# A chunked state scan: the value part summed by PE in the step's bank, its eviction on ACT, decay and sum as one DVE operation a chunk

## The chip, the core and the metric

The kernel runs on one core of a Trainium2 chip. The metric is the device time of one launch in microseconds, on that core. PE is the matmul engine, PEld its weight loads, DVE the vector engine, ACT the scalar engine, POOL the GpSimd engine, SP the engine whose queue issues most transfers.

## What is computed

The reference is one trunk layer over 128 context tokens and 512 latent tokens of width 1024. The change touches one part of it, the bidirectional RWKV-7 time mixing with 8 heads of 64. In each direction each head carries a 64x64 state:

```
def step(state, inp):
    r_t, k_t, v_t, w_t, kk_t, b_t = inp
    sa = einsum('bhvk,bhk->bhv', state, -kk_t)
    state = state * w_t + sa[..., None] * b_t[..., None, :] + v_t[..., None] * k_t[..., None, :]
    return state, einsum('bhvk,bhk->bhv', state, r_t)
```

Latent scans start from the given state, context scans from zero; the two directions are summed. Before it stand the modulation, a norm and the input projection; behind it a norm per head, the convolution's output, the output projection and a mixture of 32 experts of which each token uses two.

## The kernel before

The scan is computed in chunks of 64 tokens. Five units of 16 chunks each are worked off: units 0 to 3 hold two pairs of heads over the 512 latent tokens in one direction and are done in 8 steps of 2 chunks; unit 4, the last, holds all pairs and directions of the 128 context tokens in 2 steps of 8 chunks. A chunk holds a pair of heads, one in each half of the partitions.

For each unit there is a preparation, which has been spread out over the scan of the units ahead of it: the shifts (ACT scales at L811, DVE adds at L950), two low-rank projections on PE (lora, L1162) with sigmoids on ACT (L821), square (L830), the scan of log decays on DVE (L958), norm (PE L1171, DVE L966, ACT L839 and L840), exponentials (ACT L846, L847), kn, kp, ar, bk on DVE; then the Gram matrices (PE L1184, evicted by DVE at L1010), bonus, a scaling on POOL, transposes (PE L1196, evicted by ACT at L854 and L856), mv (below), and the inverse of a triangular matrix. The last is done on DVE (inv0 to inv4, L1057 and L1059) in 32-wide blocks that go out and come back over DRAM (udiag at L736 and L745, winv at L749 and L754), are copied into place by ACT (place, L863), and joined by three rounds of small matmuls on PE (place L1225, merge_y L1228, merge_z L1231), whose sums ACT (L868) and DVE (L1067, L1074) take.

`mv` is, for all 16 chunks and both heads, the product of a masked Gram block with the values (PE L1206, 32 matmuls a unit into banks 0 to 3); ACT copies it to the lower half of SAV (L876). A matmul of fp32 shows as two instructions in the trace.

A step g of the scan has four events:

- X: PE multiplies AR with the state ST into banks 6 and 7 (L1248); DVE adds mv's rows of SAV and writes XS (L1091, one instruction a head).
- T: PE multiplies the inverse in GM with XS into the same banks (L1257); ACT copies the result over mv's rows of SAV (L884). DVE multiplies the state with the chunk's decay PC into SP_ (L1101).
- S: PE multiplies BKT with SAV into bank 5 (L1266); DVE adds SP_ and writes the new state (L1107).
- Y: PE sums the output in bank 4 (L1280, L1284); DVE adds it to ysum (L1124 and, in the last unit, L1116 and L1118).

X of the next step waits for the new state (semaphore state_ready). The order of all events on each engine is fixed: PLACES holds for every event five numbers, one for each queue (PE, ACT, DVE, SP, POOL); `order` sorts the events by unit plus place, for X, T, S and Y by unit plus (step plus place) over the number of steps. Each engine works its list in that order, and where it has nothing to do for an event it goes on. In ACT's list the T of step 3 stands behind shift_r and shift_k of a coming unit, that of step 4 behind shift_v and lora_w, that of step 6 behind exp, that of step 7 behind place. Every ACT, DVE or POOL instruction is followed by a wait of its engine for its own semaphore.

When the last unit is done, PE transposes the final states (L1290), ACT copies them (L892, L894), and the output stage follows (from L1387), then the routing and the experts, whose weights stream in behind it (L1374).

Of the kernel before, what the change touches and what calls it, by code (L numbers as in the profile page):

```python
# [14 lines left out]
ALU = mybir.AluOpType  # L15
# [3 lines left out]
P = 128  # L19
# [3 lines left out]
T = TP + TS  # L23
# [3 lines left out]
C = 64  # L27
# [53 lines left out]
def build(nc, ins, consts, pos, outs):  # L81
    ctx = ExitStack()
    with ctx:
        def sem(name):
            return ctx.enter_context(nc.semaphore(name))
# [499 lines left out]
        def halves(u):  # L585
# [8 lines left out]
        FILL = ["ar", "bk", "gram0", "gram1", "gram2", "gram3", "invload", "bonus", "scale", "turn_bk", "turn_v", "mv"]  # L594
# [17 lines left out]
            "mv": (0.456, 0.472, 0.800, 0.398, 0.435),  # L612
# [7 lines left out]
            "merge_y": (0.961, 0.886, 0.925, 1.053, 0.979),  # L620
# [12 lines left out]
            "X": (0.238, 0.396, -0.015, 0.869, 0.501),  # L633
# [9 lines left out]
        def order(engine):  # L643
# [20 lines left out]
            if engine == "dve":  # L664
# [8 lines left out]
                "turn_v": [(f"v{q}", q) for q in range(4)], "mv": [(f"m{q}", q) for q in range(4)],  # L673
# [9 lines left out]
        def read_count(u, use):  # L683

            return READ[u, use]
# [13 lines left out]
        def wait_filled(eng, u, use):  # L699
            eng.wait_ge(s_summed, FILLED[u, use])  # L700
# [10 lines left out]
        s_X, s_XS, s_SA, s_SAS = sem("x_summed"), sem("x_taken"), sem("removals_summed"), sem("removals_taken")  # L711
        s_S, s_ST, s_Y, s_YS = sem("state_summed"), sem("state_ready"), sem("y_summed"), sem("y_added")
# [60 lines left out]
        def act_mix(chain):  # L773
            act = nc.scalar
            for ev, u, i in order("act"):
# [96 lines left out]
                elif ev == "mv":  # L872
                    for q in range(4):
                        wait_filled(act, u, f"m{q}")
                        h, g0 = q // 2, 8 * (q % 2)
                        chain.announce(nc.scalar.activation(  # L876
                            SAV[b][0:64, g0:g0 + 8, C * h:C * h + C],
                            psum[BANK[f"m{q}"]][0:64, :].rearrange("p (n c) -> p n c", c=C), ACT.Copy),
                            s_read[BANK[f"m{q}"]], read_count(u, f"m{q}"))
                elif ev == "T":  # L880
                    g, n = step_at(u, i), len(chunks(u, i))
                    act.wait_ge(s_SA, g + 1)
                    for h in range(2):
                        ins_ = nc.scalar.activation(SAV[b][0:64, i::steps(u), C * h:C * h + C],  # L884
                                                    psum[6 + h][0:64, 0:n * C].rearrange("p (n c) -> p n c", c=C),
                                                    ACT.Copy)
                        if h == 0:
                            chain(ins_)
                    chain.announce(ins_, s_SAS, g + 1)
                elif ev == "final":  # L890
                    act.wait_ge(s_fin, 1)
                    chain(nc.scalar.activation(SL[0:64, 0:4], psum[6][0:64, :].rearrange("p (a b) -> p a b", b=P),  # L892
                                               ACT.Copy))
                    chain.announce(nc.scalar.activation(SL[0:64, 4:8], psum[7][0:64, :].rearrange("p (a b) -> p a b", b=P),  # L894
                                                      ACT.Copy), s_finc, 1)

        def dve_mix(chain):
# [7 lines left out]
            for ev, u, i in order("dve"):  # L905
# [158 lines left out]
                elif ev == "merge_y":  # L1064
                    for h in range(2):
                        wait_filled(dve, u, f"y{h}")
                        chain.announce(nc.vector.tensor_copy(  # L1067
                            Y1[32:64, 16 * h:16 * h + 16, :],
                            psum[BANK[f"y{h}"]][32:64, :].rearrange("p (n t) -> p n t", t=32)),
                            s_read[BANK[f"y{h}"]], read_count(u, f"y{h}"))  # L1070
                elif ev == "merge_z":
                    for h in range(2):
                        wait_filled(dve, u, f"z{h}")
                        chain.announce(nc.vector.tensor_copy(  # L1074
                            GM[b][0:32, 16 * h:16 * h + 16, 32:64],
                            psum[BANK[f"z{h}"]][0:32, :].rearrange("p (n t) -> p n t", t=32)),
                            s_read[BANK[f"z{h}"]], read_count(u, f"z{h}"))
                elif ev == "X":
# [10 lines left out]
                    dve.wait_ge(s_X, g + 1)  # L1089
                    for h in range(2):  # L1090
                        ins_ = nc.vector.tensor_tensor(  # L1091
                            XS[0:64, 8 * C * h:8 * C * h + n * C].rearrange("p (n c) -> p n c", c=C),
                            psum[6 + h][0:64, 0:n * C].rearrange("p (n c) -> p n c", c=C),
                            SAV[b][0:64, i::steps(u), C * h:C * h + C], ALU.add)
                        if h == 0:
                            chain(ins_)
                    chain.announce(ins_, s_XS, g + 1)
                elif ev == "T":
                    n = len(chunks(u, i))
                    pc = PC[b][:, i::steps(u)].unsqueeze(2).broadcast_to([P, n, C])  # L1100
                    chain(nc.vector.tensor_tensor(SP_[:, 0:n], ST[:, i % 2, 0:n], pc, ALU.mult))  # L1101
                elif ev == "S":
                    g, n = step_at(u, i), len(chunks(u, i))
                    dve.wait_ge(s_S, g + 1)
                    if g:
                        dve.wait_ge(s_Y, g)
                    chain.announce(nc.vector.tensor_tensor(  # L1107
                        ST[:, (i + 1) % 2, 0:n], psum[5][:, 0:n * C].rearrange("p (n c) -> p n c", c=C), SP_[:, 0:n],
                        ALU.add), s_ST, g + u + 2)
# [28 lines left out]
        def pe_mix():  # L1138
            pe = nc.tensor
            for ev, u, i in order("pe"):  # L1140
# [57 lines left out]
                elif ev == "mv":  # L1198

                    for q in range(4):  # L1200
                        wait_read(pe, u, f"v{q}")
                    for q in range(4):
                        wait_free(pe, u, f"m{q}")
                        for n in range(8):
                            gc_, h = 8 * (q % 2) + n, q // 2
                            mm = nc.tensor.matmul(psum[BANK[f"m{q}"]][0:64, n * C:(n + 1) * C],  # L1206
                                                  GM[b][64:128, GC * h + gc_, 0:C],
                                                  SAV[b][64:128, gc_, C * h:C * h + C], start=True, stop=True)
                        mm.then_inc(s_summed, 1)
# [24 lines left out]
                elif ev == "X":  # L1234
# [4 lines left out]
                    pe.wait_ge(s_ST, g + u + 1)  # L1239
                    if i == 0:  # L1240
                        for use in ("z0", "z1", "m2", "m3"):
                            wait_read(pe, u, use)
                    if g:
                        pe.wait_ge(s_SAS, g)
                    for k, gc_ in enumerate(chunks(u, i)):
                        for h in range(2):
# [997 lines left out]
```

## Time and profile before

| | us |
|---|---|
| three runs, median (lowest to highest) | 1381.35 (1379.21 to 1381.46) |
| the profiled execution | 1384.91 |
| its span | 1383.1 |
| PE busy | 1004.3 |
| DVE busy | 616.1 |
| ACT busy | 303.9 |
| first X to the last state sum | 364.3 to 713.2 |

The profile is one execution. Times in it are microseconds from its start, durations marked mean are nanoseconds. The granted clock is a share of PE's full speed; PE's busy time counts pipelined matmuls, and their ends are modelled.

### The profile page before, as it was taken

What the parts mean: (1) busy time and instruction counts of PE and PEld (TensorE: products, weight loads), DVE (VectorE), ACT (ScalarE), POOL (GpSimd) and SP (SyncE); (2) the same over time, 40 slices, a digit from 0 to 9 for tenths busy, and PEclk for the clock granted to TensorE, in tenths of its full rate; (3) what the DMA queues carried; (4) which work ended last, traced back from release to release, by engine and by line L of the source; (5) the groups of instructions that cost most, each with busy time, mean ns of one, the idle gap of its engine ahead of it and who ended that gap; (6) DMA issues with size and microseconds to landing.
All of it is one profiled execution on the core that took longest, in us unless ns stands there. A gap on an engine that the chain in (4) does not pass through costs nothing. (4 is left out here: it accounts for less than half of the span.)

```text
span 1383.1 us, 15924 instructions
## 1 busy us (share of the span) xinstructions
PE 1004.3 (73%) x6111; PEld 616.2 (45%) x6111; DVE 616.1 (45%) x1276; ACT 303.9 (22%) x517; POOL 99.3 (7%) x82
## 2 busy tenths in 40 slices
PE   1699988985686778768675699605978888788820
PEld 1355555663565646667663345502323333343310
DVE  2318997455666776877424233260111111111125
ACT  2320000416153352732115311001100010011001
POOL 0000000010000101001000000041111111011131
PEclk9799999998665757556577798756999999999975
DMA  9825421110001111011409011145999999665543
GB/s 339 301 105 228 159 78 56 31 23 9 10 22 16 24 16 24 1 17 24 155 12 365 40 46 46 46 185 192 409 419 420 419 415 416 246 235 204 209 140 137
DMA packets 81415, 215.79 MB, mean 156 GB/s; under 512 B 48406, under 2 KB 48784, under 8 KB 64448
## 3 DMA queue, kind: packets, MB, share of 16 engines
q1 hardware_dynamic: 71040, 196.13, 37.7%
q0 software_dynamic: 7520, 10.63, 2.2%
q10 hardware_dynamic: 2783, 8.06, 1.6%
q8 instruction: 47, 0.77, 0.2%
q14 instruction: 25, 0.20, 0.0%
HBM read 206.96 MB, written 22.51 MB: 166 GB/s over the span
## 5 line engine op out<-in xcount | busy, mean ns | idle before, releaser
L522 PE MATMUL bank<-arena 128*128 128x320 f32 x704 | 200.7, 445 | 14.3 <-DVE arena L414 6.1
L522 PEld LDWEIGHTS bank<-arena 128*128 128x128 f32 x704 | 135.3, 194 | 81.4 <-issue 29.9
L1968 PE MATMUL bank<-arena 128*64 128x512 f32 x512 | 128.8, 661 | 29.4 <-DMA arena<-in_expert_w_up 28.4
L922 DVE SCALAR_TENSOR_TENSOR arena<-arena 128x655 f32<-128x655 f32 x116 | 104.6, 902 | 4.6 <-DVE arena L922 0.2
L1968 PEld LDWEIGHTS bank<-arena 128*64 128x64 f32 x512 | 44.3, 152 | 113.1 <-issue 111.7
L1449 PE MATMUL bank<-arena 128*128 128x512 f32 x160 | 78.7, 655 | 11.6 <-issue 11.6
L2049 DVE TENSOR_TENSOR arena<-arena,bank 128x256 f32<-128x256 f32 x16 | 6.7, 422 | 154.7 <-ACT arena L2023 154.7
L1885 PE MATMUL bank<-arena 128*128 128x512 f32 x128 | 61.9, 640 | 12.9 <-DMA arena<-in_expert_w_up 7.2
L1990 PE MATMUL bank<-arena 128*64 128x512 f32 x256 | 60.2, 613 | 9.8 <-DVE arena L2052 9.8
L884 ACT ACTIVATE arena<-bank 64x128 f32<-64x128 f32 (+1 forms) x68 | 19.9, 292 | 171.6 <-PE bank L1257 170.3
L1449 PEld LDWEIGHTS bank<-arena 128*128 128x128 f32 x160 | 33.4, 212 | 54.2 <-issue 54.2
L1248 PE MATMUL bank<-arena 64*64 64x64 f32 x320 | 24.5, 291 | 43.4 <-DVE arena L1107 35.7
L1135 POOL TENSOR_TENSOR arena<-arena 128x2048 f32<-128x2048 f32 x5 | 18.0, 3609 | 437.6 <-PE bank L1184 437.6
L1257 PE MATMUL bank<-arena 64*64 64x64 f32 x320 | 37.0, 284 | 14.4 <-DVE arena L1091 14.4
L1954 PE MATMUL bank<-arena 128*128 128x128 f32 x128 | 19.3, 296 | 36.6 <-DMA arena<-tokens_for_experts,arena 36.6
L1885 PEld LDWEIGHTS bank<-arena 128*128 128x128 f32 x128 | 25.5, 204 | 44.2 <-issue 39.9
L1257 PEld LDWEIGHTS bank<-arena 64*64 64x64 f32 x320 | 31.2, 189 | 27.6 <-DVE arena L1091 17.2
L1059 DVE TENSOR_TENSOR arena<-arena 128x56 f32<-128x56 f32 (+22 forms) x155 | 40.7, 263 | 5.3
L1057 DVE TENSOR_TENSOR arena<-arena 128x56 f32<-128x56 f32 (+22 forms) x155 | 40.5, 261 | 5.3
L1248 PEld LDWEIGHTS bank<-arena 64*64 64x64 f32 x320 | 18.6, 188 | 47.6 <-DVE arena L1107 38.7
L1954 PEld LDWEIGHTS bank<-arena 128*128 128x128 f32 x128 | 16.1, 195 | 49.1 <-issue 49.1
L1225 PE MATMUL bank<-arena 32*32 32x32 f32 x320 | 18.1, 236 | 26.5 <-ACT arena L863 26.5
(287 smaller groups left out, 1527.4 us busy)
## 6 DMA issues: line engine op xcount, KB each, us to landing
arena<-in_expert_w_gate SPq DMA_DIRECT2D x40, 1024.0 KB, 16.3
arena<-in_expert_w_up SPq DMA_DIRECT2D x40, 1024.0 KB, 22.3
arena<-in_expert_w_down SPq DMA_DIRECT2D x40, 1024.0 KB, 20.3
arena<-in_ada_w SPq DMA_DIRECT2D x12, 2048.0 KB, 10.2
arena<-in_w_in SPq DMA_DIRECT2D x22, 512.0 KB, 3.6
arena<-expert_rows SPq DMA_DIRECT2D x10, 512.0 KB, 8.4
arena<-in_x_sample SPq DMA_DIRECT2D x8, 512.0 KB, 7.6
arena<-in_w_out SPq DMA_DIRECT2D x1, 4096.0 KB, 14.8
```

The source lines that it names most:

```text
L522: mm = nc.tensor.matmul(psum[4 + 2 * (n % 2) + half][:, 0:HALF], wring[:, n % NWIN, k], hT[:, k, half * HALF:(half + 1) * HALF], start=(k ...
L884: ins_ = nc.scalar.activation(SAV[b][0:64, i::steps(u), C * h:C * h + C], psum[6 + h][0:64, 0:n * C].rearrange("p (n c) -> p n c", c=C), A ...
L922: chain(nc.vector.scalar_tensor_tensor(acc, src, w, acc, ALU.mult, ALU.add))
L1057: chain(nc.vector.tensor_tensor(tmp, UL[:, 0:t, t:t + 1].broadcast_to(w), WI[:, t:t + 1, j0:16].broadcast_to(w), ALU.mult))
L1059: ins_ = nc.vector.tensor_tensor(WI[:, 0:t, j0:16], WI[:, 0:t, j0:16], tmp, ALU.add)
L1248: mm = nc.tensor.matmul(psum[6 + h][0:64, k * C:(k + 1) * C], AR[b][r, gc_, 0:C], ST[r, i % 2, k, :], start=True, stop=True)
L1257: mm = nc.tensor.matmul(psum[6 + h][0:64, k * C:(k + 1) * C], GM[b][0:64, GC * h + gc_, 0:C], XS[0:64, at:at + C], start=True, stop=True)
L1449: mm = nc.tensor.matmul(psum[2 * (i % 2) + n][:, :], lhs, wout[:, c, n * 512:(n + 1) * 512], start=(c == 0), stop=(c == 7))
L1885: mm = nc.tensor.matmul(psum[2 + s][:, :], xeT[:, s, c], gu[:, :, c, :], start=(c == 0), stop=(c == KD - 1))
L1954: mm = nc.tensor.transpose(psum[c // 4][:, (c % 4) * P:(c % 4 + 1) * P], xe[:, n % NG, c::KD], ident)
L1968: mm = nc.tensor.matmul(psum[2 + n % 2][r, :], xeT[:, n % 2, c, r], gu[:, :, c, :], start=(c == 0), stop=(c == KD - 1))
L1990: mm = nc.tensor.matmul(psum[5 + h][r, :], hidT[:, n % 2, c, r], wd[:, c, h * 512:(h + 1) * 512], start=(c == 0), stop=(c == 1))
```

## The change

`mv` and its ACT copies go. In each step PE now first multiplies the Gram blocks of the step's chunks with their values into banks 6 and 7 (4 matmuls, in the last unit 16), increments a new semaphore, waits for it and for the state, and accumulates AR times the state onto it. ACT copies the sum to XS; XS no longer reads SAV. X has a place in ACT's list: 0.300, so it comes right ahead of T in each step, behind the same other events as T, with bk between the two in step 7. The decay product on DVE goes; in S, DVE runs one scalar_tensor_tensor a chunk (state times a per-partition decay plus the bank), two a step, in the last unit eight. The copies of merge_y and merge_z go from DVE to ACT, and merge_y's place on ACT from 0.886 to 0.930, behind T of step 7. PE's X of step 0 waits for the reads of the transposed values where it waited for mv's.

```diff
-        FILL = ["ar", "bk", "gram0", "gram1", "gram2", "gram3", "invload", "bonus", "scale", "turn_bk", "turn_v", "mv"]
+        FILL = ["ar", "bk", "gram0", "gram1", "gram2", "gram3", "invload", "bonus", "scale", "turn_bk", "turn_v"]
...
-            "mv": (0.456, 0.472, 0.800, 0.398, 0.435),
-            "merge_y": (0.961, 0.886, 0.925, 1.053, 0.979),
+            "merge_y": (0.961, 0.930, 0.925, 1.053, 0.979),
-            "X": (0.238, 0.396, -0.015, 0.869, 0.501),
+            "X": (0.238, 0.300, -0.015, 0.869, 0.501),
...
@@ def act_mix
-                elif ev == "mv":
-                    for q in range(4):
-                        wait_filled(act, u, f"m{q}")
...
+                elif ev in ("merge_y", "merge_z"):
+                    name = ev[-1]
+                    for h in range(2):
+                        wait_filled(act, u, f"{name}{h}")
+                        rows_ = slice(32, 64) if name == "y" else slice(0, 32)
+                        dst = (Y1[32:64, 16 * h:16 * h + 16, :] if name == "y"
+                               else GM[b][0:32, 16 * h:16 * h + 16, 32:64])
+                        chain.announce(nc.scalar.activation(
+                            dst, psum[BANK[f"{name}{h}"]][rows_, :].rearrange("p (n t) -> p n t", t=32), ACT.Copy),
+                            s_read[BANK[f"{name}{h}"]], read_count(u, f"{name}{h}"))
+                elif ev == "X":
+                    g, n = step_at(u, i), len(chunks(u, i))
+                    act.wait_ge(s_X, g + 1)
+                    for h in range(2):
+                        ins_ = nc.scalar.activation(
+                            XS[0:64, 8 * C * h:8 * C * h + n * C], psum[6 + h][0:64, 0:n * C], ACT.Copy)
+                        if h == 0:
+                            chain(ins_)
+                    chain.announce(ins_, s_XS, g + 1)
@@ def dve_mix
-                elif ev == "merge_y":
...
-                elif ev == "merge_z":
...
                 elif ev == "X":
...
-                    dve.wait_ge(s_X, g + 1)
-                    for h in range(2):
-                        ins_ = nc.vector.tensor_tensor(
-                            XS[0:64, 8 * C * h:8 * C * h + n * C].rearrange("p (n c) -> p n c", c=C),
-                            psum[6 + h][0:64, 0:n * C].rearrange("p (n c) -> p n c", c=C),
-                            SAV[b][0:64, i::steps(u), C * h:C * h + C], ALU.add)
...
-                elif ev == "T":
-                    n = len(chunks(u, i))
-                    pc = PC[b][:, i::steps(u)].unsqueeze(2).broadcast_to([P, n, C])
-                    chain(nc.vector.tensor_tensor(SP_[:, 0:n], ST[:, i % 2, 0:n], pc, ALU.mult))
                 elif ev == "S":
                     g, n = step_at(u, i), len(chunks(u, i))
                     dve.wait_ge(s_S, g + 1)
                     if g:
                         dve.wait_ge(s_Y, g)
-                    chain.announce(nc.vector.tensor_tensor(
-                        ST[:, (i + 1) % 2, 0:n], psum[5][:, 0:n * C].rearrange("p (n c) -> p n c", c=C), SP_[:, 0:n],
-                        ALU.add), s_ST, g + u + 2)
+                    for k, gc_ in enumerate(chunks(u, i)):
+                        ins_ = nc.vector.scalar_tensor_tensor(ST[:, (i + 1) % 2, k], ST[:, i % 2, k], PC[b][:, gc_:gc_ + 1],
+                                                              psum[5][:, k * C:(k + 1) * C], ALU.mult, ALU.add)
+                        if k < n - 1:
+                            chain(ins_)
+                    chain.announce(ins_, s_ST, g + u + 2)
@@ def pe_mix
-                elif ev == "mv":
...
                     if g == 0:
                         pe.wait_ge(s_zeva, NZ)
                         pe.wait_ge(s_zevd, NZ)
-                    pe.wait_ge(s_ST, g + u + 1)
                     if i == 0:
-                        for use in ("z0", "z1", "m2", "m3"):
+                        for use in ("z0", "z1", "v0", "v1", "v2", "v3"):
                             wait_read(pe, u, use)
                     if g:
                         pe.wait_ge(s_SAS, g)
-                    for k, gc_ in enumerate(chunks(u, i)):
-                        for h in range(2):
-                            r = slice(64 * h, 64 * h + 64)
-                            mm = nc.tensor.matmul(psum[6 + h][0:64, k * C:(k + 1) * C], AR[b][r, gc_, 0:C],
-                                                  ST[r, i % 2, k, :], start=True, stop=True)
+                    for part in range(2):
+                        if part == 1:
+                            mm.then_inc(s_MV, 1)
+                            pe.wait_ge(s_MV, g + 1)
+                            pe.wait_ge(s_ST, g + u + 1)
+                        for k, gc_ in enumerate(chunks(u, i)):
+                            for h in range(2):
+                                out = psum[6 + h][0:64, k * C:(k + 1) * C]
+                                r = slice(64 * h, 64 * h + 64)
+                                if part == 0:
+                                    mm = nc.tensor.matmul(out, GM[b][64:128, GC * h + gc_, 0:C],
+                                                          SAV[b][64:128, gc_, C * h:C * h + C],
+                                                          start=(k == 0), stop=False, skip_group_check=True)
+                                else:
+                                    mm = nc.tensor.matmul(out, AR[b][r, gc_, 0:C], ST[r, i % 2, k, :],
+                                                          start=False, stop=True, skip_group_check=True)
                     mm.then_inc(s_X, 1)
```

## Rows read from the trace of the kernel before

**Rows 1.** Windows: stretch, length, busy of PE, PEld, DVE, ACT, POOL; clock, DMA, GB/s
```profile
360.00:712.00 352.00, 260.59 (x3056) 216.57 (x3056) 240.15 (x618) 123.70 (x225) 14.44 (x4) 0.63 0.12 30
446.90:454.00 7.10, 5.60 (x58) 4.76 (x60) 5.41 (x9) 0.54 (x2) 0.00 (x0) 0.50 0.01 2
454.00:474.00 20.00, 13.39 (x164) 10.46 (x164) 13.83 (x34) 8.50 (x16) 3.61 (x1) 1.00 0.18 41
...
484.00:499.00 15.00, 14.74 (x68) 7.12 (x68) 12.61 (x31) 7.15 (x11) 0.00 (x0) 0.52 0.00 0
...
505.00:529.40 24.40, 17.41 (x272) 16.11 (x272) 14.04 (x26) 8.14 (x12) 0.00 (x0) 0.51 0.15 23
```

**Rows 2.** Who waited for whom, 360 to 717 us (total, times, longest)
```profile
ACT arena L884 <- PE bank L1257: 170.3, 27, 16.9
...
PE bank L1248 <- DVE arena L1107: 35.7, 16, 4.7
```

**Rows 3.** Timeline, where the output stage begins (start, us, engine, line)
```profile
717.42 1.32 PE L1387 MATMUL bank<-arena 128*128 128x320 f32 x4 [1.46 <-ACT arena L894]
```

**Rows 4.** Groups by line and shape, 200 to 900 us
```profile
L1091 DVE TENSOR_TENSOR arena<-bank,arena 64x128 f32<-64x128 f32 x64 | 18.2, 284 | 15.5 <-PE bank L1248 13.6
...
L884 ACT ACTIVATE arena<-bank 64x128 f32<-64x128 f32 x64 | 17.5, 273 | 145.2 <-PE bank L1257 143.9
...
L1107 DVE TENSOR_TENSOR arena<-bank,arena 128x128 f32<-128x128 f32 x32 | 9.4, 293 | 7.6 <-PE bank L1266 6.5 <-DVE arena L1059 0.2
...
L1002 DVE SCALAR_TENSOR_TENSOR arena<-arena 128x128 f32<-128x128 f32 x8 | 2.8, 353 | 0.3
...
L1091 DVE TENSOR_TENSOR arena<-bank,arena 64x512 f32<-64x512 f32 x4 | 2.7, 684 | 2.3 <-PE bank L1248 2.1
L884 ACT ACTIVATE arena<-bank 64x512 f32<-64x512 f32 x4 | 2.4, 598 | 26.5 <-PE bank L1257 26.4
```

**Rows 5.** Timeline, steps 1 to 3 of unit 1
```profile
456.94 4.33 DVE L1010 TENSOR_TENSOR arena<-bank,arena 128x512 f32<-128x512 f32 x6
...
474.71 0.60 DVE L1091 TENSOR_TENSOR arena<-bank,arena 64x128 f32<-64x128 f32 x2 [0.30 <-PE bank L1248]
...
476.23 6.71 PE L1206 MATMUL bank<-arena 64*64 64x64 f32 x61
...
483.03 0.29 DVE L1101 TENSOR_TENSOR arena<-arena 128x128 f32<-128x128 f32 x1
```

**Rows 6.** Timeline, steps 4 and 5 of unit 1
```profile
484.97 3.78 PE L1162 MATMUL bank<-arena 64*128 64x512 f32 x4
...
488.41 1.41 ACT L821 ACTIVATE arena<-bank,arena 128x512 f32<-128x512 f32 x2
...
488.68 1.11 PE L1257 MATMUL bank<-arena 64*64 64x64 f32 x8
...
497.41 2.48 DVE L958 TENSOR_TENSOR_SCAN arena<-arena 128x512 f32<-128x512 f32 x2
```

**Rows 7.** Timeline, T in both steps of the last unit
```profile
694.70 3.67 PE L1257 MATMUL bank<-arena 64*64 64x64 f32 x32 [1.57 <-DVE arena L1091]
...
706.99 2.08 PE L1257 MATMUL bank<-arena 64*64 64x64 f32 x32 [1.58 <-DVE arena L1091]
```

**Rows 8.** Timeline of ACT ahead of the scan
```profile
324.58 2.48 ACT L876 ACTIVATE arena<-bank 64x512 f32<-64x512 f32 x4
```

**Rows 9.** Timeline, steps 6 and 7 of unit 1
```profile
507.30 1.06 ACT L847 ACTIVATE arena<-arena 128x1024 f32<-128x1024 f32 x1
...
518.19 1.11 PE L1257 MATMUL bank<-arena 64*64 64x64 f32 x8
518.35 0.59 ACT L868 ACTIVATE arena<-bank 32x512 f32<-32x512 f32 x1 [1.12 <-PE bank L1225]
```

**Rows 10.** Timeline, unit 3
```profile
655.24 0.60 DVE L1091 TENSOR_TENSOR arena<-bank,arena 64x128 f32<-64x128 f32 x2
...
666.43 0.34 SPq L749 DMA_DIRECT2D winv<-arena  x1
```

More of the change, by code:

```diff
@@ L672, in build @@
                 "bonus": [("b0", 2), ("b1", 3)], "turn_bk": [(f"t{q}", q) for q in range(4)],
-                "turn_v": [(f"v{q}", q) for q in range(4)], "mv": [(f"m{q}", q) for q in range(4)],
+                "turn_v": [(f"v{q}", q) for q in range(4)],
                 "place": [("ta0", 0), ("ta1", 1)], "merge_y": [("y0", 2), ("y1", 3)],
@@ L711, in build @@
         s_X, s_XS, s_SA, s_SAS = sem("x_summed"), sem("x_taken"), sem("removals_summed"), sem("removals_taken")
+        s_MV = sem("from_values")
         s_S, s_ST, s_Y, s_YS = sem("state_summed"), sem("state_ready"), sem("y_summed"), sem("y_added")
@@ L1063, in dve_mix @@
                             chain.announce(ins_, s_inv, u + 1)
-                elif ev == "merge_y":
-                    for h in range(2):
[L1066 to L1070, printed above, removed]
-                elif ev == "merge_z":
-                    for h in range(2):
[L1073 to L1077, printed above, removed]
                 elif ev == "X":
@@ L1088, in dve_mix @@
                         chain.announce(ins_, s_ST, g + u + 1)
-                    dve.wait_ge(s_X, g + 1)
-                    for h in range(2):
-                        ins_ = nc.vector.tensor_tensor(
-                            XS[0:64, 8 * C * h:8 * C * h + n * C].rearrange("p (n c) -> p n c", c=C),
-                            psum[6 + h][0:64, 0:n * C].rearrange("p (n c) -> p n c", c=C),
-                            SAV[b][0:64, i::steps(u), C * h:C * h + C], ALU.add)
-                        if h == 0:
-                            chain(ins_)
-                    chain.announce(ins_, s_XS, g + 1)
-                elif ev == "T":
-                    n = len(chunks(u, i))
-                    pc = PC[b][:, i::steps(u)].unsqueeze(2).broadcast_to([P, n, C])
-                    chain(nc.vector.tensor_tensor(SP_[:, 0:n], ST[:, i % 2, 0:n], pc, ALU.mult))
                 elif ev == "S":
@@ L1197, in pe_mix @@
                         mm.then_inc(s_summed, 1)
-                elif ev == "mv":
[L1200 to L1209, printed above, removed]
                 elif ev in ("place", "merge_y", "merge_z"):
@@ L1244, in pe_mix @@
                         pe.wait_ge(s_SAS, g)
-                    for k, gc_ in enumerate(chunks(u, i)):
-                        for h in range(2):
-                            r = slice(64 * h, 64 * h + 64)
-                            mm = nc.tensor.matmul(psum[6 + h][0:64, k * C:(k + 1) * C], AR[b][r, gc_, 0:C],
-                                                  ST[r, i % 2, k, :], start=True, stop=True)
+                    for part in range(2):
[14 more added lines that the diff above has]
+                                                          start=False, stop=True, skip_group_check=True)
                     mm.then_inc(s_X, 1)
```

4 lines of the change are left out of this document (removed).

## The prediction

> **What bounds the kernel now.** I read the table by stages first: between 360 and 712 us PE, DVE and ACT are busy 261, 240 and 124 of 352 us, so no engine is full, and the stage is a chain of handovers [rows 1]. Its clock column matters too: PE has about half of full speed (1.2 GHz) in most stretches and all of it (2.4) in 454 to 474 us. Then the waits in that stage: PE waits 36 us in front of X for DVE's new state, 16 times, while ACT waits 170 us for T's sums [rows 2]. ACT has room, but it serves in the order of its own list, so what counts is what stands there ahead of X. The chain that ended last does not reach back before 737 us; the timeline shows that the output stage's first matmul is released by ACT's copy of the final states [rows 3]. The expert loads are issued behind that stage, so I pass a shift of the scan on in full.
>
> **The prices.** A pair of X evictions is 2 x 284 ns on DVE; the same tiles on ACT take 273 ns each, a 512-wide one 598 ns against DVE's 684 (T's rows stand for ACT) [rows 4]. So ACT gains 0.02 us a step, 0.2 us in each of the last two. The Trainium skill, "Perfetto Trace Analysis", section Optimizing Scalar/DVE Operations, states an overhead of about 125 ns for DVE on PSUM and 51 ns for ScalarE; by that 34 pairs would give some 5 us back, and the sum below would end near +1.5. The rows show 11 ns for the small tile, and the measurement decides.
>
> DVE's removed work in a step: 2 evictions and the decay product, 2 x 284 ns + 0.29 us, about 0.95 us with gaps [rows 4, 5]. Its state sum was one 293 ns instruction; it becomes one operation a chunk, 128x64 with a pointer scalar. No row has that. Two rows of one width (353 against 293 ns at 128x128) say that the form adds 60 ns, and DVE's evictions (284 at 128 wide, 684 at 512) say 1.04 ns an element, so I take 0.29 us each, 0.61 a pair (bounds: 0.45 without those 60 ns, and 0.74, twice 353 with a gap) [rows 4]. The path from S to the next X gets 0.32 us longer. With eight chunks it is 2.6 us against 0.69.
>
> PE: mv's 64 issues a unit go (61 of them are the 6.71 us in one piece) [rows 5]. Four matmuls (8 issues) per step come in front of X. All read the same half of the partitions, as T's do, so I take T's 1.11 us at half clock, and 2.08/3.67 of it, as its 32 issues show, at full [rows 6, 7]. PE then waits for its own semaphore; as it drains anyway, I add 0.05 us (bounds 0 and 0.3, DVE's wait behind PE's X at 474.71 [rows 5]). Call it MV. It costs nothing where PE waits for the state, and 1.16 us where PE is the late one.
>
> **In front of the scan.** ACT's four mv copies, 2.48 us from 324.58, stand ahead of shift, sigmoid, square and norm of unit 1, after whose eviction DVE does the last inverse part [rows 8]. PE and DVE have room there. **-2.5 us**, on place.0 and so on X0.
>
> **Unit 1, followed once** (times of before, then the shift; it starts at 446.9).
> Step 0: DVE no longer puts ar ahead of the z copies, which gives X 0.6 us; MV takes 1.16; X starts 0.56 later.
> Step 1: MV is exposed, X is 1.2 later. DVE's gram evictions, which waited behind XS, start sooner: the last ends at 461.27 [rows 5] plus 0.1. The inverse's DMAs hide the rest.
> Step 3: without XS (0.60 us at 474.71) and T, DVE begins inv1, inv2 0.5 earlier, the new state is there 0.8 earlier. PE had been held by mv until 482.94, while DVE came out of inv2 for T at 483.03: removing mv gives almost nothing by itself [rows 5].
> Step 4: PE does X, then lora_w (3.78 us). ACT's order puts both lora_w sigmoids (1.41 us from 488.41) ahead of X's eviction. X's copy ends at 489.3, T starts there and not at 488.68: +0.7 [rows 6]. S follows, +0.7, and then MV is exposed: X of step 5 is 1.15 more, 1.85 later, and norm's matmuls, which had waited for ACT's square, 1.3 later. DVE was in the scan until 499.9 [rows 6], so norm's eviction, and with it inv4, the store and place, come at the old time: the earlier gain is spent.
> Step 6: X's copy stands behind exp (until 508.36) [rows 9]; S is some 2 us later and the next X, with its MV, 3.4, still just ahead of place's transposes, for which PE waited: absorbed.
> Step 7: X's copy stands behind place's two copies, the second at 518.35 for 0.59 [rows 9]. It ends at 519.55; T starts then and not at 518.19. **+1.4 us**, with nothing behind it: merge_y, S, Y and merge_z follow on PE without a gap.
> Unit 0: the same, but the gram evictions and norm's matmuls come some 0.5 later in relation: **+1.9**. Unit 2: shifts and sigmoids are 128 wide and take ACT twice as long, T of step 4 is 2.8 later and norm's eviction 1.2; with step 7's 1.4, **+2.6**.
> No transfer is moved. ACT's wait for X holds back T's copy, which needs X anyway, and nothing of the preparation that could have started within it.
>
> **Unit 3** has no shifts and no lora. DVE's XS and T stood between the inverse's parts: at 655.24 XS starts, and the inverse is stored at 666.43 [rows 10]. Gram evictions +0.7 (half clock, so MV of step 1 weighs more), S +0.3, then -0.9 ahead of inv1 (XS and T), -2.2 ahead of inv3 (T, XS, T and the waits for mv's end and Y's sums), -1.3 ahead of inv4 (XS, T and a wait, less S): the store comes 3.4 earlier, step 7 is again +1.4: **-2.0**.
>
> **Last unit**, eight chunks, nothing to hide behind. MV before X of step 0: T's 32 issues took 3.67 us at half clock; less the earlier merge copy, +3.0. MV before X of step 1, 2.08 us at full clock; the two evictions -0.35; the final transposes need the state, whose sums now take 2.6 us, but PE's Y covers all but 0.2 [rows 7]. **+5.0**.
>
> **Sum:** -2.5 + 1.9 + 1.4 + 2.6 - 2.0 + 5.0 = **+6.4 us**, of which I take 6: the profiled execution, 1384.91 us with a span of 1383.1, would be 1391. It stood 3.6 above the median of the runs, 1381.35, and the same difference gives **1387.5 us**. Ends of this case: MV's wait 0 or 0.3 us and the clock of single steps make it +3 to +10.
>
> **Rivals.**
> 1. *DVE's relief reaches the inverse in all units* (faster). Place: step 4 and 5. If T of step 4 starts no later than before and MV of step 5 hides, norm's eviction ends earlier in units 0 to 2, and the store gains 3.4 us as in unit 3. Then -2.5 - 4 x 3.4 + 4 x 1.4 + 5.0 = -5.5: 1376. It decides from the point where the store of unit 1 comes over 1.4 us sooner. For it: the DVE work removed. Against: ACT's order, which is written out, and PE's 14.7 busy of 15 us there [rows 1]. Chance 0.20.
> 2. *The clock pays it back* (no change). PE went to full speed after the busy stretches 446.9 to 454 and 484 to 499, and had half in 505 to 529 [rows 1]. With MV in PE's gaps and no mv block it may hold full speed through the last unit. There T's 3.67 becomes 2.08 [rows 7], MV's the same, X and S save 0.8 each: 4.8 us back, total +1.5: 1383. The Trainium skill, "TensorE: Matmul & The Clock Gate", section Why this matters for your kernels, says that continuous work takes PE to full clock and gaps take it back; by that rule the direction is right, and how far is not in the rows. Chance 0.15.
> 3. *The clock is lost in the grams* (slower by more). If the full stretch of 454 to 474 goes in units 0 to 2, four grams of 16 issues each become PE's; T's 32 took 3.67 against 2.08 us [rows 7], so 0.8 us each, +10 on top: 1397. Chance 0.10.
> 4. *It does nothing*, state path and block both covered: 1381. PE's 36 us of waits for the state speak against. Chance 0.05.
> The forecast has 0.50.
>
> A measurement of this kernel tells about 0.2%, 2.8 us, from no change. Faster: rival 1, 0.20. Same: rivals 2 and 4, 0.20. Slower: the forecast and rival 3, 0.60. The range 1376 to 1395 leaves out rival 3 and the lower half of rival 1.
>
> **What would show it.** ACT's copy of X waiting behind the lora_w sigmoids, exp and place; PE idle some 1.4 us after place's transposes in each unit; the scan starting 2 to 3 us sooner; unit 3 shorter by 2 and units 0 to 2 longer by 1 to 3; the last unit longer by 5, with 32 MV issues before each X; a DVE sum near 0.29 us. Wrong if the winv store of units 1 and 2 moves by over 1.4 us, or if the windows' clock column differs from before in the scan.

## The result and the profile after

The changed kernel takes 1388.28 us (median of 14 runs, 1385.45 to 1392.31) where the kernel before took 1379.37 in runs beside them (14 runs, 1376.56 to 1385.19): ratio 1.0054 with a 95% interval of [1.0043, 1.0065], or 7.4 us slower (the medians themselves lie 8.9 apart; the ratio is what is compared below). The two profiled executions hide this: 1385.45 us with a span of 1383.6 against 1384.91 with 1383.1. The changed kernel's stood 2.8 us below the median of its 14 runs, that of before 5.5 above the median of its 14. In the traces the changed kernel reaches turn_bk of unit 0 2.7 us sooner (304.35 against 307.01) and takes 3.0 us less from the final transposes to the end (665.2 against 668.2), both outside the stretch that the change is meant for; between them it is 6.2 slower. So the stages are compared here, and both kernels were profiled a second time (below).

The windows that answer to [rows 1], of the changed kernel (stretch, length, busy of PE, PEld, DVE, ACT, POOL; clock, DMA, GB/s):

```profile
360.00:712.00 352.00, 254.58 (x3036) 207.53 (x3036) 200.08 (x529) 142.26 (x291) 14.44 (x4) 0.64 0.12 30
443.10:456.00 12.90, 11.38 (x106) 9.90 (x108) 5.54 (x10) 2.18 (x8) 0.00 (x0) 0.50 0.01 1
456.00:470.00 14.00, 12.31 (x142) 9.79 (x139) 7.55 (x17) 5.74 (x12) 3.61 (x1) 0.92 0.27 57
```

DVE is 40 us less busy, ACT 19 more. In unit 1, which starts at 443.06, PE has half clock up to 456, and with 0.92 over the next 14 us it has it some 2 us longer: 15 us into the unit. Before, it had full clock 7 us after the unit's start [rows 1].

Who waits for whom in the scan (total, times, longest), the changed kernel:

```profile
DVE arena L1092 <- PE bank L1251: 78.1, 16, 13.0
...
PE bank L1233 <- DVE arena L1092: 36.3, 14, 3.9
PE bank L1242 <- ACT arena L886: 36.2, 23, 4.6
```

L1233 is X, L886 its copy, L1242 T, L1251 S, L1092 the new state. PE still waits 36.3 us for the state, as the 35.7 of [rows 2]. Its wait ahead of T is 36.2 us, where DVE's eviction had cost it 14.4 before. And DVE, which now waits 78.1 us for S, waited 17.9 before: the relieved engine stands idle behind a step that PE and ACT bring late. The two lines of before:

```profile
DVE arena L1107 <- PE bank L1266: 17.9, 9, 6.5
...
PE bank L1257 <- DVE arena L1091: 14.4, 16, 1.6
```

Groups by line and shape of the changed kernel:

```profile
L1092 DVE SCALAR_TENSOR_TENSOR arena<-arena,bank 128x64 f32<-128x64 f32 x80 | 22.6, 282 | 97.9 <-PE bank L1251 78.1 <-issue 17.5
...
L886 ACT ACTIVATE arena<-bank 64x128 f32<-64x128 f32 x64 | 17.4, 272 | 67.4 <-PE bank L1233 66.0
...
L886 ACT ACTIVATE arena<-bank 64x512 f32<-64x512 f32 x4 | 2.4, 592 | 13.6 <-PE bank L1233 13.6
```

The sum by chunk takes 282 ns, a pair with its gap 0.60 us; X's copies take 272 and 592 ns. The forecast had 0.29, 0.61, 273 and 598.

### The profile page after: what moved, and what is told of

It reads as the page before. It is cut to its first block and busy times, and to the rows that moved or that the text cites. A ratio compares the mean times of both kernels' runs of the same rounds, so it can differ in the third digit from the quotient of the medians.

```text
span 1383.6 us, 15893 instructions
## 1 busy us (share of the span) xinstructions
PE 992.5 (72%) x6111; PEld 606.1 (44%) x6111; DVE 582.9 (42%) x1200; ACT 323.7 (23%) x585; POOL 99.6 (7%) x82
## 3 DMA queue, kind: packets, MB, share of 16 engines
HBM read 206.96 MB, written 22.51 MB: 166 GB/s over the span
## 5 line engine op out<-in xcount | busy, mean ns | idle before, releaser
L522 PE MATMUL bank<-arena 128*128 128x320 f32 x704 | 200.7, 445 | 14.3 <-DVE arena L414 6.1
L522 PEld LDWEIGHTS bank<-arena 128*128 128x128 f32 x704 | 135.2, 194 | 81.5 <-issue 29.8
L1870 PE MATMUL bank<-arena 128*128 128x512 f32 x128 | 61.9, 640 | 12.9 <-DMA arena<-in_expert_w_up 7.1
L1092 DVE SCALAR_TENSOR_TENSOR arena<-arena,bank 128x64 f32<-128x64 f32 x80 | 22.6, 282 | 97.9 <-PE bank L1251 78.1
L1242 PE MATMUL bank<-arena 64*64 64x64 f32 x320 | 37.7, 288 | 36.2 <-ACT arena L886 36.2
L1434 PEld LDWEIGHTS bank<-arena 128*128 128x128 f32 x160 | 32.8, 208 | 53.2 <-issue 53.2
L1242 PEld LDWEIGHTS bank<-arena 64*64 64x64 f32 x320 | 31.9, 193 | 50.4 <-ACT arena L886 43.0
L1233 PE MATMUL bank<-arena 64*64 64x64 f32 x320 | 22.9, 289 | 37.4 <-DVE arena L1092 36.3
L1939 PE MATMUL bank<-arena 128*128 128x128 f32 x128 | 19.4, 296 | 36.4 <-DMA arena<-tokens_for_experts,arena 36.4
L1870 PEld LDWEIGHTS bank<-arena 128*128 128x128 f32 x128 | 25.4, 204 | 44.2 <-issue 39.9
L1070 DVE TENSOR_TENSOR arena<-arena 128x56 f32<-128x56 f32 (+22 forms) x155 | 40.7, 263 | 5.3
L886 ACT ACTIVATE arena<-bank 64x128 f32<-64x128 f32 (+1 forms) x68 | 19.8, 291 | 81.0 <-PE bank L1233 79.6
L2008 ACT ACTIVATE arena<-bank 128x256 f32<-128x256 f32 x16 | 6.2, 385 | 137.8 <-PE bank L1953 137.7
L1229 PE MATMUL bank<-arena 64*64 64x64 f32 x320 | 35.1, 274 | 4.3 <-issue 4.3
## 6 DMA issues: line engine op xcount, KB each, us to landing
arena<-in_w_out SPq DMA_DIRECT2D x1, 4096.0 KB, 15.9
```

The source lines that it names most:

```text
L522: mm = nc.tensor.matmul(psum[4 + 2 * (n % 2) + half][:, 0:HALF], wring[:, n % NWIN, k], hT[:, k, half * HALF:(half + 1) * HALF], start=(k ...
L1070: ins_ = nc.vector.tensor_tensor(WI[:, 0:t, j0:16], WI[:, 0:t, j0:16], tmp, ALU.add)
L1092: ins_ = nc.vector.scalar_tensor_tensor(ST[:, (i + 1) % 2, k], ST[:, i % 2, k], PC[b][:, gc_:gc_ + 1], psum[5][:, k * C:(k + 1) * C], ALU. ...
L1229: mm = nc.tensor.matmul(out, GM[b][64:128, GC * h + gc_, 0:C], SAV[b][64:128, gc_, C * h:C * h + C], start=(k == 0), stop=False, skip_grou ...
L1233: mm = nc.tensor.matmul(out, AR[b][r, gc_, 0:C], ST[r, i % 2, k, :], start=False, stop=True, skip_group_check=True)
L1434: mm = nc.tensor.matmul(psum[2 * (i % 2) + n][:, :], lhs, wout[:, c, n * 512:(n + 1) * 512], start=(c == 0), stop=(c == 7))
```

## The experiments

Each ratio is against the kernel before on the same chip; the us are the ratio's difference times before's median. The other columns are read from the timeline, where an X counts from its matmuls with the state: A is the first X of a unit to place's first transposes, for units 0 to 3; B is from there to the first X of the next unit; G is X of step 1 to X of step 2, in which the grams (the Gram matrices' matmuls) lie. With full clock through the grams G is 7.0 us, with half clock through most or all of them 9.2 to 9.8. "Clock" is the mean granted clock over all runs.

| kernel | ratio | us | clock | A | B | G |
|---|---|---|---|---|---|---|
| before | 1 | 0 | 0.805 | 67.8 67.8 70.3 61.7 | 14.8 14.8 14.8 14.9 | 7.9 7.8 7.7 9.4 |
| before, second profile | | | | 68.1 68.4 71.8 61.2 | 14.8 14.8 14.8 14.9 | 7.9 7.7 7.9 9.1 |
| changed | 1.0054 [1.0043, 1.0065] | +7.4 | 0.802 | 67.1 70.1 71.4 54.6 | 16.8 17.1 16.8 19.3 | 7.0 9.6 7.0 7.0 |
| changed, second profile | | | | 70.0 69.8 74.9 54.2 | 16.8 17.1 16.8 19.3 | 9.8 9.5 9.8 7.0 |
| no values | (below) | | 0.801 | 67.4 66.0 70.2 54.9 | 15.7 15.9 15.7 15.7 | 7.3 7.0 7.0 8.2 |
| values alone | 1.0080 [1.0057, 1.0103] | +11.0 | 0.794 | 69.6 69.7 73.0 61.2 | 15.7 15.7 15.7 18.0 | 9.2 9.2 9.2 9.2 |
| ACT's order, all three | 0.9976 [0.9959, 0.9993] | -3.3 | 0.802 | 68.2 65.1 71.4 54.4 | 15.4 15.4 15.4 17.9 | 9.8 7.0 9.8 7.0 |
| step 7 only | 1.0033 [1.0015, 1.0051] | +4.6 | 0.800 | 67.0 70.2 74.7 57.6 | 15.4 15.4 15.4 17.9 | 7.0 9.8 9.8 9.5 |
| step 4 only | 0.9993 [0.9971, 1.0014] | -1.0 | 0.804 | 64.8 65.2 68.4 54.5 | 16.8 17.1 16.8 19.4 | 7.0 7.0 7.0 7.0 |
| X on DVE | 1.0079 [1.0056, 1.0102] | +10.9 | 0.794 | 67.8 70.1 73.1 61.8 | 15.4 15.4 15.4 17.9 | 7.8 9.8 9.8 9.8 |
| one sum | 1.0050 [1.0031, 1.0069] | +6.9 | 0.801 | 69.9 69.8 74.5 54.7 | 16.8 17.1 16.8 19.4 | 9.5 9.2 9.5 6.7 |
| merges on DVE | 1.0097 [1.0077, 1.0116] | +13.4 | 0.796 | 70.3 70.4 71.9 54.4 | 17.1 17.1 17.1 19.4 | 9.5 9.8 7.0 7.0 |
| old last unit | 0.9957 [0.9943, 0.9972] | -5.9 | 0.802 | 68.3 68.0 71.3 61.1 | 15.4 15.4 15.4 14.2 | 9.8 9.5 9.8 9.5 |
| before, mv.0 late, merges on ACT | 0.9950 [0.9932, 0.9969] | -6.9 | 0.807 | 67.4 68.4 71.1 59.4 | 14.3 14.3 14.3 14.3 | 7.9 7.9 7.7 7.7 |

B hardly varies between kernels of one structure, while A moves with G. So I take B, and A less G, as the schedule's, and G as mostly the clock's. A less G by itself, units 0 to 3:

| kernel | A less G |
|---|---|
| before, both profiles | 59.9 60.0 62.6 52.3; 60.2 60.7 63.9 52.1 |
| changed, both profiles | 60.1 60.5 64.4 47.6; 60.2 60.3 65.1 47.2 |
| no values | 60.1 59.0 63.2 46.7 |
| values alone | 60.4 60.5 63.8 52.0 |
| ACT's order, all three | 58.4 58.1 61.7 47.4 |
| step 4 only | 57.8 58.2 61.4 47.5 |
| X on DVE | 60.1 60.3 63.3 52.0 |

Two profiles of one kernel differ in it by at most 0.4 us in units 0 and 3, 0.7 in unit 1 and 1.2 in unit 2; what is smaller than that is not read.

**No values.** X as before, `start=True`, without the values loop and its semaphore.

> The changed kernel with the values product left out altogether: X is AR times the state alone, as before, without the four (last unit: sixteen) matmuls and the semaphore ahead of it, so XS lacks the part of the values. It gives the whole price of the values matmuls in the step. By the forecast's steps they cost 3.67 and 2.08 us in the last unit and in units 0 to 3 next to nothing at the end of a unit, since the inverse's transfers and norm's eviction swallow them: 5.8 us less than the changed kernel, that is some +1.6 us against before. By the rival theory that they are exposed in three steps of every unit (X of steps 0, 1 and 5, 1.16 us each, four units) it is 14 us more: about -12 against before. By the theory that the clock made units 1 and 2 longer, it lies between, and the windows show more or less full clock in the grams of units 1 and 2.

The time, 1341.42 us, can't be used: without the values the tokens are routed otherwise, and 199.60 MB are read from HBM where the changed kernel reads 206.96. The scan doesn't depend on that. B falls by 1.13 us in units 0 to 2 and by 3.7 ahead of the last unit, and the last unit goes from 26.2 to 25.3: 8 us. The way to the first X of unit 0 adds 1.0, and inside the units A less G falls by nothing, 1.5, 1.2 and 0.8. From turn_bk to the final transposes it is 13.6 us less than in the first profile of the changed kernel (400.5 against 414.1), 1.1 of it in G, and 19.4 less than in the second. So the price lies between the 5.8 and the 19.8, and the forecast had it too small. The 1.13 is the matmuls ahead of each unit's first X, which the forecast had as 1.16. It let the inverse's transfers swallow them; but unit 0 is no longer behind them without the values (60.1 both times), so nothing there hid them.

**Values alone.** The kernel before with mv's block gone and the values loop in X; XS by a plain DVE copy; `SP_`, the single sum and DVE's merge copies stay.

> The kernel before with the values part alone moved into the step (semaphore and all); DVE evicts X as a plain copy, decay product, single sum and merge copies stay as before. Forecast's steps: front -2.5, last unit +5.7, units 0 to 3 near 0 because ACT's list has no X in it: +3.2 against before. If the units' loss in the changed kernel (1.2, 4.6 and 3.1 us in units 0 to 2) comes from ACT's order, it is gone here; if it comes from the values matmuls (exposed, or taking the grams' clock), it is here in full: +10 or more, since unit 3's gain from DVE's relief is missing.

+11.0, so +3.2 is wrong, although ACT's list has no X. A is 1.7, 2.0 and 2.7 us longer in units 0 to 2, G is 9.2 in all four units, and the mean clock is 0.794. From turn_bk to the final transposes this kernel takes 14.4 us more than before (first profile): 4.0 in G, 2.8 ahead of the first X of units 1 to 3 (B +0.9 each), 7.0 ahead of and in the last unit, 1.9 in A less G, and the front gives 1.3 back. There is no relief of DVE to set against them: unit 3 stays at 52.0.

**ACT's order.**

```diff
-            placed += [(u + (i + PLACES[ev][col]) / steps(u), (ev, u, i))
+            early = {4: -0.22, 6: -0.5} if engine == "act" else {}
+            placed += [(u + (i + PLACES[ev][col] + (early.get(i, 0.0) if ev == "X" else 0.0)) / steps(u), (ev, u, i))
...
+                    if u:
+                        x_taken(chain, u - 1, 7)
```

(`x_taken` is the copy of X; the call stands in place, between its two copies into GM and its two from the banks.)

> The changed kernel with three places of ACT's list changed: its copy of X ahead of the lora_w sigmoids in step 4, ahead of norm's exponentials' follower exp in step 6, and in step 7 between place's two block copies and its two bank copies. Forecast: the 1.4 us of step 7 goes in each of four units, and the 0.7 of step 4 is absorbed: 5.6 less than the changed kernel, about +1.8 against before. If the units' loss is the clock's or the values matmuls' own, it stays within 2 us of the changed kernel (+5.5 to +7.5).

It gives 10.8 us back, twice what was expected, and is 3.3 us faster than before. B falls by 1.4 us, behind unit 1 by 1.7: step 7 as forecast. But A falls as well. So step 7 and step 4 were taken apart.

**Step 7 only** (`early = {}`).

> The changed kernel with ACT's order changed in step 7 alone (the copy of X between place's block copies and its bank copies); steps 4 and 6 as in the change. The forecast put the whole loss of ACT's order here, 1.4 us in four units, and let norm's eviction swallow step 4: by it this run equals the one with all three places changed, -3.3 against before. If step 4 reaches the end of the unit too (X of step 4 to X of step 5 was 13.1 us in the changed kernel and 11.3 with the other order), only about half of the 10.7 us comes back: +1 to +3 against before, and step 4 still takes 13.1.

**Step 4 only** (`early = {4: -0.22}`, place untouched).

> The changed kernel with ACT's copy of X ahead of the lora_w sigmoids in step 4 and nothing else. With all three places changed the kernel was 10.8 us faster than the changed one (ratios 0.9976 and 1.0054), with step 7 alone 2.9. If the rest is step 4's delay going through norm to the end of the unit: X of step 4 to X of step 5 falls from 13.1 to 11.3, place comes some 1.8 us sooner in units 0 to 2, and the time is 5 to 8 us below the changed kernel, 0 to +2 against before. If norm's eviction swallowed it, as the forecast had it, place stays and the time is that of the changed kernel (+7.4).

Step 7 gives 2.9 us of 10.8, less than either value expected (B falls by 1.4 to 1.7 in each unit as it should; the grams have half clock in three units in this profile). Step 4 gives 8.4, just more than was expected. By the intervals each of these two differences is uncertain by some 3 us. Step 6 has no run of its own; the two already make up the 10.8, and A less G is no smaller with all three than with step 4 alone. A of unit 0 is 67.05 us in the changed kernel and 64.78 here, both with a G of 7.0; before it was 67.84, with a G of 7.9. Step 4 in unit 0, first in the changed kernel (start, us, engine, line, idle time ahead of it):

```profile
398.80 1.41 ACT L821 ACTIVATE arena<-bank,arena 128x512 f32<-128x512 f32 x2
...
400.24 0.58 ACT L886 ACTIVATE arena<-bank 64x128 f32<-64x128 f32 x2
...
400.87 1.11 PE L1242 MATMUL bank<-arena 64*64 64x64 f32 x8 [1.74 <-ACT arena L886]
...
402.23 0.26 DVE L1070 TENSOR_TENSOR arena<-arena 128x96 f32<-128x96 f32 x1
...
406.42 0.60 DVE L1092 SCALAR_TENSOR_TENSOR arena<-arena,bank 128x64 f32<-128x64 f32 x2 [3.93 <-PE bank L1251]
...
416.46 0.34 SPq L749 DMA_DIRECT2D winv<-arena  x1
```

and with X ahead of the sigmoids (one line lower in that kernel):

```profile
396.51 0.58 ACT L887 ACTIVATE arena<-bank 64x128 f32<-64x128 f32 x2 [4.97 <-PE bank L1234]
...
400.05 1.12 PE L1243 MATMUL bank<-arena 64*64 64x64 f32 x8
...
405.61 0.60 DVE L1093 SCALAR_TENSOR_TENSOR arena<-arena,bank 128x64 f32<-128x64 f32 x2 [2.12 <-PE bank L1252]
...
415.83 0.34 SPq L750 DMA_DIRECT2D winv<-arena  x1
```

The same place in the kernel before:

```profile
410.30 0.26 DVE L1059 TENSOR_TENSOR arena<-arena 128x96 f32<-128x96 f32 x1
...
411.95 0.29 DVE L1107 TENSOR_TENSOR arena<-bank,arena 128x128 f32<-128x128 f32 x1 [1.39 <-PE bank L1266]
```

Read each from its unit's first X (364.27 before, 359.22 changed, 360.66 with step 4 moved). DVE ends inv3 (L1059, L1070) at +46.3 before and at +43.3 in the changed kernel: 3.0 us gained, 0.9 of them in G. Then it idles 3.93 us for S, since T had to wait for X's copy behind the sigmoids, and lora_a stands behind T on PE; its sum starts at +47.7 before, +47.2 changed, +45.0 with the copy moved. The inverse's store goes the same way: +58.4 before (422.65), +57.2, +55.2.

Step 7 of unit 1 in the changed kernel, where X's copy stands behind place's second one, which ends at 517.69:

```profile
517.72 0.58 ACT L886 ACTIVATE arena<-bank 64x128 f32<-64x128 f32 x2
...
518.35 1.11 PE L1242 MATMUL bank<-arena 64*64 64x64 f32 x8 [1.62 <-ACT arena L886]
```

**X on DVE.** ACT's X goes, DVE has a tensor_copy of both banks at its old places.

> The changed kernel with X's eviction given back to DVE, as a plain copy at its old places; the rest as in the change. Forecast's steps: step 7's 1.4 us goes in four units, as in the run with ACT's other order, but DVE is 0.6 us a step fuller, of which unit 3 loses some 2 us of its gain: 3 to 4 less than the changed kernel, +4 against before. If DVE's relief is worth something in all units, it is slower than the changed kernel (+8 to +11).

The expected +4 didn't come; the time is the other one named, that of a relief which is worth something in all units. The run takes away ACT's delay (step 4 to step 5 is 11.3 us instead of 13.1, B is 1.4 shorter) and is still 3.5 us slower than the changed kernel, with the mean clock at 0.794. In unit 3, A is 7.2 us longer, 2.8 of it in G: there DVE's relief is worth 4.4. In units 0 and 1 A less G is that of the changed kernel and of before, and in unit 2 it lies between before's two. Against the kernel with the copy moved in step 4 it is 2.3, 2.1 and 2.0 us more. So X on ACT frees DVE by some 2 us in each of these units, and the place behind the sigmoids takes all of it back. The clock took part in this run's price: its grams are slow in units 1 to 3, where the changed kernel's first profile has only unit 1's.

**One sum.** Decay product in T, one sum in S, as before.

> The changed kernel with DVE's state step as before: a decay product in T and one sum over both chunks in S. Forecast's steps: the path from S to the next state is 0.32 us shorter, but PE does the values matmuls meanwhile, so it shows in few steps; in the last unit 0.2 us. DVE's relief shrinks by 0.29 us a step between the inverse's parts. Expected within 2 us of the changed kernel (+5.5 to +9.5 against before). If the sum by chunk is a main price of the change, it is 4 us or more below the changed kernel.

The same as the changed kernel, the last unit too (26.2 us both times). The form of the state step is worth nothing that these runs resolve.

**Merges on DVE.**

> The changed kernel with the copies of merge_y and merge_z given back to DVE. Forecast's steps: the copies are 0.09 us longer each and the z copies stand behind ar again, 0.6 us at each unit's first X: some 3 us above the changed kernel, +10 against before. If the merge copies were worth nothing, it equals the changed kernel, +7.4.

+13.4, 6 us above the changed kernel where 3 were expected. B shows only 0.3 us a unit, the first X 0.9 more; the rest isn't in the schedule's columns. This kernel's clock is 0.796 against 0.802. Why that is so stays open.

**Old last unit.** The kernel with ACT's three places; for the last unit mv in one piece during unit 3, DVE's add in X, decay product and one sum.

> The kernel with ACT's other order, and the last unit done as before: its values part in one piece during unit 3 with ACT's copies, DVE's add in X, decay product and one sum. The last unit's values matmuls ahead of X took 3.67 and 2.08 us by the forecast; if that is so, the first X of the last unit to the final transposes falls from 27.0 to about 24 us, its first X comes 2 to 3 us sooner relative to unit 3, and the time is 5 us below the run with ACT's other order, -8 against before. If the block of 6.7 us in unit 3 costs what the step saved, it stays at -3.

2.6 us below the kernel it started from, half of what was expected. B ahead of the last unit falls by 3.7 us and the last unit by 2.6 (27.0 to 24.4), but A of unit 3 rises from 54.4 to 61.1: G is 9.5 there instead of 7.0, and the other 4.2 us come with mv's block, which lies in that unit again.

**Before, with two of the gains.** mv of unit 0 at 0.75 in each engine's list where it stood earlier (behind norm and exp of unit 1), and the merge copies on ACT.

> The kernel before with two of the change's gains and none of its costs: mv of unit 0 behind norm and the exponentials of unit 1, on PE and ACT, and the merge copies on ACT. Expected: front -2.5; at each unit's start the z copies without ar ahead of them and 0.09 us shorter, some 0.8 us in five places: -6 against before. If the front's gain needs mv gone and not only moved (PE's 6.7 us then stand ahead of place), only the merge copies' -3 is left.

Met, with the lowest ratio of all, 0.9950 [0.9932, 0.9969], though the old last unit's interval overlaps it. From turn_bk to the first X it takes 54.0 us where before had 57.3 and 57.0 (changed 54.9), and B is 0.45 shorter.

**Both kernels again.**

> The kernel before, profiled a second time. If the clock of the grams differs between executions of one kernel, X of step 1 to X of step 2 (7.9, 7.8, 7.7 and 9.4 us in units 0 to 3 of the first profile) takes values nearer 7.0 in some units and 9.8 in others here; if it belongs to the kernel, the four are within 0.3 us of the first.

> The changed kernel, profiled a second time. X of step 1 to X of step 2 took 7.0, 9.6, 7.0 and 7.0 us in units 0 to 3 of the first profile. If chance sets which unit has the slow grams, it is another here, and unit 1 without slow grams is 84 to 85 us long; if it belongs to the kernel, unit 1 is again 87.1.

Before repeats itself, within 0.3 us in G. The changed kernel doesn't: G is 9.8, 9.5 and 9.8 in units 0 to 2 where it had been 7.0, 9.6 and 7.0. Unit 1 with full clock in its grams was not seen in this kernel, but unit 0 was 83.8 us long with full clock there and 86.8 with half. Unit 0's grams, X of step 1 to step 2, in the first profile of the changed kernel:

```profile
366.40:373.40 7.00, 6.01 (x103) 5.16 (x101) 5.72 (x9) 1.09 (x4) 2.03 (x1) 1.00 0.01 2
```

and in the second, with the stretch ahead of the clock's rise:

```profile
366.10:375.30 9.20, 8.87 (x96) 7.98 (x96) 4.75 (x8) 1.09 (x4) 1.54 (x1) 0.58 0.01 2
...
365.00:372.00 7.00, 6.94 (x62) 6.30 (x62) 2.79 (x5) 1.09 (x4) 0.00 (x0) 0.50 0.00 0
```

PE was busy 6.94 of 7 us at 1.2 GHz before it got 2.4, and full clock came after 372, where the first profile has it over the whole of the grams.

## Why the prediction came out as it did

The sum was +6.4 us. From turn_bk to the final transposes the changed kernel takes 6.2 us more in the first pair of profiles (414.1 against 407.9) and 8.8 in the second (419.9 against 411.2), and the runs say +7.4. The terms follow in the columns of the table above. The prediction counts each unit from its old times; the 0.6 us by which it lets the first X start later stands here with B and comes off A. In us:

| term | forecast | first pair | second pair |
|---|---|---|---|
| turn_bk to the first X of unit 0 | -1.9 | -2.4 | -2.1 |
| A of units 0, 1, 2 | -0.1, -0.6, +0.6 | -0.8, +2.3, +1.1 | +1.9, +1.4, +3.1 |
| A of unit 3 | -4.0 | -7.1 | -7.0 |
| B behind units 0, 1, 2 (step 7's 1.4 in each) | +2.0 each | +2.0, +2.3, +2.0 | +2.0, +2.3, +2.0 |
| B ahead of the last unit (step 7's 1.4, the values' 3.0) | +4.4 | +4.4 | +4.4 |
| rest of the last unit | +2.0 | +2.5 | +0.7 |
| sum | +6.4 | +6.2 | +8.8 |

G, for whose clock the sum had no term, is part of A: -0.9, +1.8, -0.7 and -2.4 in the first pair, +1.8, +1.8, +1.8 and -2.1 in the second. Without it A comes out as +0.1, +0.5, +1.8, -4.7 and +0.1, -0.4, +1.3, -4.8: unit 3's schedule is close to the forecast.

**Right.** The front; step 7 (1.4 us, and 1.7 behind unit 1); the size of the values matmuls ahead of each first X; the last unit, in the first pair; the prices by instruction. The Trainium skill's overheads ("Perfetto Trace Analysis", Optimizing Scalar/DVE Operations) would, as an estimate, have ended near +1.5; the rows after, 272 ns on ACT where DVE took 284, don't bear that out for these tiles.

**Wrong inside a right sum: units 0 to 2 up to place.** The step that failed is "Step 4 ... DVE was in the scan until 499.9, so norm's eviction, and with it inv4, the store and place, come at the old time". DVE wasn't the late one. In unit 0 it was 3.0 us ahead by the end of inv3 (2.1 without G's share), where the forecast had the state of step 3 only 0.8 earlier, and the late copy of X took 2.3; the experiment that moves this one copy brings place 2.3 us sooner at equal G. In unit 2, also at equal G, it is 3.0. So the relief of rival 1 is there in units 0 to 2 as well: with the copy moved, A less G is 2.1, 1.8 and 1.3 us below the first profile of before, where the rival said 3.4, and 2.3, 2.1 and 2.0 below the kernel with X on DVE. ACT's order in step 4 spends it. Both were taken too small, and the two errors had opposite signs. A second step failed beside it: "The inverse's DMAs hide the rest" of the values matmuls at a unit's start. Without these matmuls the first X comes 1.1 us sooner and the rest of unit 0 is as long as with them, so there they were paid in full.

That the sum came out at +6.4 is in part luck. In the first profile units 0 to 2 cost 2.6 us more than forecast in A and unit 3 gave 3.1 more back, 2.4 of it by its grams' clock. In the second, A alone is 3.5 us above its forecast.

**The clock.** Rival 3 said 0.8 us a gram, 3.2 a unit, in three units, and gave it 0.10. The price holds between full and half clock (G 7.0 against 9.8, 2.8 us a unit). Against before, whose G was 7.8, only 1.8 of it is lost, in one unit in one profile and in three in the other. And the reverse came in unit 3, whose grams, at half clock for the most part before, had full clock after. The mean over the runs went from 0.805 to 0.802. Within the changed kernel's runs, 0.001 of clock went with 0.57 us (correlation -0.81 over 14), so by that slope some 1.7 of the 7.4 us are the clock's. The slopes of the five other kernels with 11 or 12 runs are 0.4 to 1.0, which gives 1 to 3 us. This part is an estimate; no run holds the clock still. By the Trainium skill ("TensorE: Matmul & The Clock Gate", Why this matters for your kernels) continuous work brings full clock; here the windows agree only in part: PE was busy 6.94 of 7 us and stayed at half clock that long, and full clock then came behind most of the grams. What makes the grams of the changed kernel catch it in one execution and miss it in another stays open.

**The signs named ahead.** Two would have made it wrong, and both showed. The clock column differs in the grams (over the whole scan it is 0.63 before and 0.64 after). And the winv store of units 1 and 2 moved, but later and not sooner. Counted from the unit's first X it went in unit 1 from 58.0 us to 60.4,

```profile
504.91 0.34 SPq L749 DMA_DIRECT2D winv<-arena  x1
```

```profile
503.44 0.34 SPq L749 DMA_DIRECT2D winv<-arena  x1
```

(before, then changed; the first X is at 446.90 and 443.06), in unit 2 from 60.6 to 61.9: by 2.4 and 1.3 us. In the second pair of profiles it is 1.4 and 4.1. Of these, 1.8 us are G, but for unit 2 in the first pair, where G fell by 0.7. One unit in each pair is past the 1.4 us named. With the copy of step 4 moved the stores come at 55.7 and 58.6. The sum stayed right because of the cancellation above, and not because the units kept their times.

## What to carry to other kernels

Work moved to an engine with room is served in the order of that engine's list. Before a copy on the critical chain is given to such an engine, look for what stands ahead of it there: one copy a unit, moved ahead of two sigmoids, was worth 8.4 us, about the whole of the change's loss (ratio 0.9993 [0.9971, 1.0014] with it moved). The gain of a change can lie in parts that its main idea doesn't need: here the front and the merge copies needed none of the rest, and together they did at least as well as every other version. And a single pair of profiles is not a comparison: these two differed by 0.5 us where the runs differ by 7.4.

## What was unexpected of the hardware

One and the same program had its grams at 2.4 GHz in one execution and at 1.2 GHz in another, 7.0 against 9.8 us for the same stretch, three such units in one profile and one in the other, while the kernel before showed 7.7 to 7.9 in units 0 to 2 both times. And the mean clock differed from 0.807 to 0.794 between kernels that do nearly the same matmuls and differ in the place of small work and the engine that does it. Whether the slower kernels are slow by the clock, or have less clock because PE waits more, no run separates.
